# Small results computed in the place of cached keys and states, and stored by one transfer

**Trace summary.** How to read it: one execution, slowest core, us unless ns; L and a number is a source line. 1 busy time by engine, 2 the same in 40 slices (tenths; PEclk the granted TensorE clock), 3 DMA queues, 4 the chain that set the end, 5 groups by cost and what they waited for, 6 DMA issues and landing times.

```text
span 661.1 us, 10973 instructions; the slowest of 8 cores (651.4 to 661.1 us)
## 1 busy us (share of the span) xinstructions
PE 620.0 (94%) x3125; PEld 419.8 (63%) x3125; DVE 563.4 (85%) x821; ACT 487.1 (74%) x699; POOL 26.4 (4%) x54
## 2 busy tenths in 40 slices
PE   2999999899999999889999999999899989999996
PEld 2996888598966666446666666665555555555553
DVE  2988897858798979799999999998888888888896
ACT  4863655556489767898888888887777877787773
POOL 0000000000000000000000000000000000000010
PEclk9999999799999999899999999999999999999998
DMA  8972577339899999999999999999999999999991
GB/s 202 346 268 87 176 248 238 132 127 316 295 262 308 328 338 326 334 352 343 343 344 313 352 346 341 342 331 338 341 338 348 340 339 334 334 345 348 337 333 58
DMA packets 29111, 196.11 MB, mean 297 GB/s; under 512 B 3794, under 2 KB 4314, under 8 KB 5878
## 3 DMA queue, kind: packets, MB, share of 16 engines
q1 hardware_dynamic: 27156, 191.81, 86.3%
q10 hardware_dynamic: 1898, 3.61, 1.8%
HBM read 194.14 MB, written 1.27 MB: 296 GB/s over the span
## 4 chain that ended last, share of the span: by engine, by line
PE 67%; DMA 18%; SPq 4%; DVE 4%; ACT 3%; issue 3%; POOL 0%; DVEq 0%; ACTq 0%; POOLq 0%
PE ps L569 30%; PE ps L573 16%; DMA ring_o<-units 10%; DMA ring_h<-units 5%; PE ps L547 4%; SPq L471 4%; PE ps L544 3%; PE ps L554 2%; ACT w_hi L906 2%; PE ps L552 2%; PE ps L515 2%; DMA x<-x 1%; DMA ring<-units 1%; DVE conv L1587 1%; PE ps L517 1%
## 5 line engine op out<-in xcount | busy, mean ns | idle before, releaser
L1218 DVE TENSOR_TENSOR low_ring<-ring,w_hi 128x1024 fp32r<-128x1024 f32 x162 | 191.4, 1220 | 24.2 <-ACT w_hi L906 23.6
L906 ACT ACTIVATE w_hi<-ring 128x1024 fp32r<-128x1024 f32 x162 | 163.8, 1051 | 61.2 <-DMA ring<-units 27.4
L569 PE MATMUL ps<-w_hi,h_hi 128*70 128x512 f32 x352 | 139.1, 395 | 2.3 <-ACT w_hi L906 2.3
L569 PE MATMUL ps<-w_hi,h_lo 128*70 128x512 f32 x352 | 138.7, 394 | 0.0
L1218 DVE TENSOR_TENSOR low_ring_e<-ring_e,w_hi 128x1024 fp32r<-128x1024 f32 x72 | 84.6, 1220 | 10.8 <-ACT w_hi L906 10.7
L1218 DVE TENSOR_TENSOR low_ring_h<-ring_h,w_hi 128x1024 fp32r<-128x1024 f32 x72 | 84.9, 1220 | 10.2 <-ACT w_hi L906 10.2
L906 ACT ACTIVATE w_hi<-ring_e 128x1024 fp32r<-128x1024 f32 x72 | 72.9, 1055 | 19.2 <-DMA ring_e<-units 9.2
L906 ACT ACTIVATE w_hi<-ring_h 128x1024 fp32r<-128x1024 f32 x72 | 72.2, 1049 | 9.2 <-DMA ring_h<-units 6.4
L569 PE MATMUL ps<-w_hi,gate_hi 128*70 128x512 f32 x176 | 70.6, 401 | 4.2 <-DVE gate_lo L1599 2.2
L569 PEld LDWEIGHTS ps<-w_hi,h_hi 128*70 128x70 f32 x352 | 49.3, 140 | 34.8 <-issue 3.3
L569 PEld LDWEIGHTS ps<-w_hi,h_lo 128*70 128x70 f32 x352 | 49.4, 140 | 32.3 <-issue 0.6
(11 more groups left out here) (322 smaller groups left out, 1022.4 us busy)
## 6 DMA issues: line engine op xcount, KB each, us to landing
ring<-units SPq DMA_DIRECT2D x81, 1024.0 KB, 20.9
ring_e<-units SPq DMA_DIRECT2D x36, 1024.0 KB, 24.1
ring_h<-units SPq DMA_DIRECT2D x36, 1024.0 KB, 26.1
ring_v<-units SPq DMA_DIRECT2D x12, 1024.0 KB, 27.0
ring_o<-units SPq DMA_DIRECT2D x11, 1024.0 KB, 27.2
x<-x SPq DMA_DIRECT2D x3, 1032.0 KB, 13.2
param<-param ACTq DMA_DIRECT2D x1, 1187.0 KB, 10.4
x<-x SPq DMA_DIRECT2D x2, 516.0 KB, 7.5
```

The lines of the kernel that those rows point to most:

```text
L569: pe.matmul(to, tokens(k, part), upper[:, i * cols:(i + 1) * cols], start=(start and part == 0), stop=False, skip_group_check=True)
L906: nc.scalar.activation(split_at(n, half)[0], raw(n)[:, half * HALF:(half + 1) * HALF], ACT.Copy).then_inc(s("w_hi"), 1)
L1218: tt(lower, raw(n)[:, half * HALF:(half + 1) * HALF], upper.bitcast(F32), SUB).then_inc(s("w_lo"), 1)
```

**Starting point.**

| what | value |
|---|---|
| time, median of 2 runs | 664.11 us (662.54 to 665.68) |
| the profiled execution's own time | 662.59 us |
| its span on the slowest core | 661.1 us (cores: 651.4 to 661.1) |
| busy: TensorE, VectorE, ScalarE | 620.0, 563.4, 487.1 us |
| chain that ended last | PE 67%, DMA 18%, SPq 4%, DVE 4%, ACT 3%, issue 3% |
| HBM read, written, mean rate over the span | 194.14 MB, 1.27 MB, 296 GB/s |
| queue of ScalarE's transfers (q10) | 1898 packets, 3.61 MB, 1.8% of 16 engines |

**Task.**

```python
h = rmsnorm(x, norm1)
au, av, bq, bk, bv, cq, ck, cv, co, ci, cf = jnp.split(h @ w_in, IN_OFFSETS, axis=-1)
a_out, a_vrows = chunk_mlp(gelu(au), gelu(av), ...)         # a_vrows: result chunk_v
q, k = rmsnorm(bq, b_q_gain), rmsnorm(bk, b_k_gain)         # k, v: results (kv_out)
b_out = swa_prompt(q, k, v, ...)                            # or swa_sample, with cached keys and values
C = decay * C + einsum('bsh,bshd,bshe->bhde', wc, kc, vc)   # mLSTM state: results c_end, c_new
n = decay * n + einsum('bsh,bshd->bhd', wc, kc)             # n_new, and the last column of c_end
x += concat(a_out, b_out, c_out) @ w_out
f, new_buf = conv_ffn(rmsnorm(x, norm2), w_up, ffn_conv_w, ffn_conv_b, w_down, conv_buf)
x += f                                                      # result y; new_buf: result tail
```

**Change tried.**

`c_new` and `n_new` are computed in the place of `c_state` and `n_state`, `c_end` is written over `k_cache`, and `chunk_v` into `causal`, all inside `param`, whose fields are reordered so that these lie side by side. One store of the stretch from `k_cache` to `n_state` (128 x 584 floats) takes the place of four stores. It is issued behind ScalarE's last work on the feed-forward part, ahead of the store of `tail`. The store of keys and values (`kv_out`) moves from the step `scores1` into the step `v_own`. The wait for all stores ahead of the feed-forward part stays, and now covers `m_out` and `kv_out` alone. The host takes the results from the one array.

```diff
-                         ("causal", NT), ("k_cache", 2 * P), ("v_cache", 2 * P), ("c_state", 2 * P), ("n_state", 2)])
+                         ("v_cache", 2 * P), ("k_cache", 2 * P), ("causal", NT), ("c_state", 2 * P), ("n_state", 2)])
+SMALL_N = 2 * P + NT + 2 * P + 2
+SMALL_C, SMALL_V, SMALL_NEW = 0, 2 * P + 2, 2 * P + NT
...
-    c_new = r_x.take("c_new", [P, 2, P])
-    n_new = r_x.take("n_new", [P, 2])
...
-    c_end = r_x.take("c_end", [P, 2, P + 1])
...
-    chunk_v = sb.take("chunk_v", [P, 4])
...
+    c_new, n_new = c_state, n_state
+    small_out = param[:, PARAM["k_cache"][0]:PARAM["n_state"][1]]
+    c_end = small_out[:, SMALL_C:SMALL_C + 2 * (P + 1)].rearrange("p (a e) -> p a e", a=2)
+    chunk_v = small_out[:, SMALL_V:SMALL_V + 4]
...
                 nc.scalar.activation(c_end[:, 1, :], ps[:, 4, 0:P + 1], ACT.Copy).then_inc(s("c_end_read"), 1)
-                act.wait_ge(s("c_end_read"), 1)
-                store(act, io["c_end"], c_end[:])
-                store(act, io["c_new"], c_new[:])
-                store(act, io["n_new"], n_new[:])
...
             if name == "v_own":
                 act.wait_ge(s("v_own"), 1)
+                act.wait_ge(s("k_ready"), 1)
+                store(act, io["kv_out"], bkv[:])
                 act.wait_ge(s("vz_zero"), 1)
...
-                if i:
-                    store(act, io["kv_out"], bkv[:])
...
-            if name == "chunk_v":
-                act.wait_ge(s("chunk_v"), 1)
-                store(act, io["chunk_v"], chunk_v[:])
...
         act.wait_ge(s("stored"), stored[0])
-        step("chunk_v")
...
+        act.wait_ge(s("c_end_read"), 1)
+        act.wait_ge(s("chunk_v"), 1)
+        store(act, io["small_out"], small_out)
         act.wait_ge(s("tail"), NG)
         store(act, io["tail"], tail[:])
```

More of the change, by code:

```diff
@@ L1545, in step @@
                 link(o)
-                tt(chunk_v[:], ps[:, 6, 4 * NT:4 * NT + 4], par("g_av"), MULT).then_inc(s("chunk_v"), 1)
+                tt(chunk_v, ps[:, 6, 4 * NT:4 * NT + 4], par("g_av"), MULT).then_inc(s("chunk_v"), 1)
                 tt(mix[:, 0:4, :], mix[:, 0:4, :], au[:], MULT).then_inc(s("mix_a"), 1)
@@ L1663, in build_program @@
               "x_tok": [NT, D]}
-    outs = {"y": [NT, D], "kv_out": [P, 2, NS], "c_end": [P, 2, P + 1], "c_new": [P, 2, P], "n_new": [P, 2],
-            "m_out": [4, 2], "tail": [P, FC, 2, 5], "chunk_v": [P, 4]}
+    outs = {"y": [NT, D], "kv_out": [P, 2, NS], "small_out": [P, SMALL_N], "m_out": [4, 2], "tail": [P, FC, 2, 5]}
     io = {n: nc.dram_tensor(n, shape, F32, kind="ExternalInput").ap() for n, shape in shapes.items()}
@@ L1807 @@
     kv_s = np.stack([q["kv_out"][:, :, SS] for q in r]).transpose(2, 0, 1).reshape(2, 1, CORES, 1, 2, 64)
-    end = last["c_end"].reshape(2, 64, 2, P + 1).transpose(2, 0, 1, 3).reshape(4, 64, P + 1)
+    end = last["small_out"][:, SMALL_C:SMALL_C + 2 * (P + 1)].reshape(2, 64, 2, P + 1).transpose(2, 0, 1, 3).reshape(4, 64, P + 1)
     c_prompt, n_prompt = end[None, None, :, :, 0:P], end[None, None, :, :, P]
-    c_sample = np.stack([q["c_new"].transpose(1, 0, 2).reshape(4, 64, P) for q in r])[None]
-    n_sample = np.stack([q["n_new"].T.reshape(4, 64) for q in r])[None]
+    new = np.stack([q["small_out"][:, SMALL_NEW:SMALL_N] for q in r])
+    c_sample = new[:, :, 0:2 * P].reshape(CORES, P, 2, P).transpose(0, 2, 1, 3).reshape(1, CORES, 4, 64, P)
+    n_sample = new[:, :, 2 * P:].transpose(0, 2, 1).reshape(1, CORES, 4, 64)
     m_prompt = last["m_out"][:, 0][None, None]
@@ L1820 @@
     conv_sample = np.stack([conv_rows(q["tail"], 3) for q in r])[None]
-    chunk_v = np.stack([q["chunk_v"].T.reshape(1, 512) for q in r])[None]
+    chunk_v = np.stack([q["small_out"][:, SMALL_V:SMALL_V + 4].T.reshape(1, 512) for q in r])[None]
     outs = (y_prompt, y_sample, kv[0], kv[1], kv_s[0], kv_s[1], c_prompt, n_prompt, m_prompt, c_sample, n_sample, m_sample,
```

**Outcome.** The edit saved 1.1% of the run time.

| what | before | after |
|---|---|---|
| time, median | 662.51 us (10 runs, 659.98 to 665.68) | 654.73 us (11 runs, 652.93 to 657.04) |
| ratio, 95% interval | | 0.9888 [0.9868, 0.9909] |
| the profiled execution's own time | 662.59 us | 654.02 us |
| its span, slowest core; all cores | 661.1 us; 651.4 to 661.1 | 652.4 us; 644.8 to 652.4 |

The change makes the kernel 1.1% faster, 7.4 us (662.51 x 0.0112). The forecast was 0.8 us.

The account below looks back on a forecast made before the run. The prediction took the weight stream and the TensorE products using it up, side by side, to set the end. From 664.1 us it subtracted 0.8 us for store bytes, all else zero: 663.3 us, range 659.8 to 666.0 us.

Parts of the forecast that it names:

- stores were priced by their bytes: Weight stream from about 180 us: removing four stores, 260 KB at 341 GB/s, saves 0.8 us if transfers are the limit.
- The stream sets the end: From about 180 us: the weight stream and the products using it up, side by side, set the end; the change touches neither.
- ScalarE's issues cost nothing: At 180 to 182 us: three store issues, 1.7 us together, counted zero because a TensorE product ended the next w_hi.
- The earlier store of keys and values costs and brings nothing: Ahead of the own values' copies: one issue of up to 0.72 us, counted zero because w_hi also waits for TensorE.
- The store at the end is free: At about 647 us, ahead of tail: 292 KB should land before y is issued 9 us later; counted zero.
- The way to slower that the prediction named: At the end: y waits 2.0 us for 292 KB at 150 GB/s, plus a 0.6 us issue; about 666.7 us.

**Why the prediction was right or wrong.**

It forecast 663.3 us (659.8 to 666.0), a gain of 0.8 us; the kernel took 654.73 us against 662.51, a ratio of 0.9888 [0.9868, 0.9909], or 7.4 us less. It started from 664.1 us, the median of two runs; ten runs give 662.51, so 1.6 us of the distance to the forecast time lie in the start.

**The main cause.** The kernel before stored two tiny results, `n_new` (128 rows of 8 B) and `chunk_v` (128 rows of 16 B), as contiguous blocks of 1 and 2 KB in the middle of the saturated weight stream, at about 181 and 220 us. Put back alone into the changed kernel, these 3 KB took the gain away (ratio to before 0.998 [0.9929, 1.0032]), and the weight stream lost 2.3 us and 0.9 us more around them than without them (time lost is what its bytes fall short of 340 GB/s). The same packets from the same places of the program, but written 2336 B apart, left the gain in place (0.9867 [0.9845, 0.9889]).

**The step that failed: stores were priced by their bytes.** The prediction said that the four stores' 260 KB at the stream's 341 GB/s are worth 0.8 us. For the two large stores that is about right: `c_end` and `c_new` put back alone cost the stream 0.9 us and kept the ratio at 0.9885. For the two small ones it is not: 3 KB, by bytes 0.01 us, cost 3.2 us. A DMA rate of 268 GB/s from 180 to 200 us, at a DMA share of 1.00, stood in the profile beside 341 GB/s later, and was taken as given. (340 - 268) x 20 us is 1.4 MB, or 4.2 us, five times what the stores' bytes explain; that gap was the sign, and the view of the DMA in short slices shows it before any run.

**The stream sets the end: right, and more firmly than it was put.** The prediction gave the stores' bytes a price only "if the transfers are the limit", beside a busy TensorE. They are: 60 MB of weights are there 5.5 us earlier than before (245.1 against 250.6 us), and 191 MB still 5.4 us earlier, and the slowest core's TensorE, which lacked work for 4.4 us between 400 and 520 us before, lacks none there after.

**ScalarE's issues cost nothing: right.** Three issues of 1.7 us together stood ahead of a rounding of weights that waited for TensorE 2.01 us; without them it waits 1.76 us. With two of them back (`c_end` and `c_new`), the time kept its gain (0.9885).

**The earlier store of keys and values costs and brings nothing: right, as far as the runs tell.** With it back in its old place the ratio was 0.9858 [0.9763, 0.9952], and 60 MB of weights were there at 245.5 us, against 245.1.

**The store at the end is free: right.** It was issued at 639.1 us, its last packet ended at 641.0, and `y` went out at 647.9. From the last weight load to the end of a core it takes 12.5 us, against 13.1 before (medians of the cores). The way to slower that the prediction named, `y` waiting 2.0 us for the store's 292 KB, did not happen.

**The range.** It came from the spread of two times and one price. A stretch where the rate fell by a fifth and whose reason was not known should have widened it towards faster by the 4.2 us that it lacked. The lower end would then have been 655.6 us, still above the 654.73 us measured, as the start was 1.6 us too high.

What is not settled. Of the 7.4 us, the stream's lead explains 5.4 to 5.6, and 0.6 lie behind the last weight load; the rest, 1.2 to 1.4 us, was not traced, and single executions of the kernel after spread over 4 us. Close and distant tiny stores were each compared with the kernel before on their own chip, not with each other on one. How far apart the pieces must be wasn't tried. What holds the stream up stays open; it is not only the storing core's own engines and queue, since cores were held up several microseconds ahead of the first packet of their own tiny store.

The Trainium skill, "DMA: Bandwidth & Descriptors", section "Specifications", puts the least size for full rate at 512 B, below which the engine reads, changes and writes back. By size alone both placements of the tiny stores would cost the same; the traces show 3.9 us of loss from 180 to 200 us with the pieces side by side, against 2.0 with the pieces apart. That such changes to neighbouring bytes have to wait for one another would fit this, but no run here shows such a reading back.

**What to carry to other kernels.**

In a stretch where the DMA share is 1.0, compare the GB/s with the best stretch of the same stream; a gap larger than the bytes of the other transfers has a cause to look for, and the slices of the DMA view around each small transfer show it. A low busy digit in such a slice need not mean idle engines: a packet's whole time stands in the slice where it starts, so a digit also falls behind packets that take long. Results of a few bytes per partition should not be stored as a dense block while a stream runs: put them beside larger results in one row per partition, or store them when the stream is nearly over. The delay of a saturated stream was still there at its end here, 5.5 us at 60 MB and 5.4 us at 191 MB, however far away the engine that waited for it.

**What was not expected of the hardware.**

128 writes of 8 B into 1 KB held up a core's whole stream for about 2 us, while the records of these packets are 0.009 us each. The cost shows in the packets beside them. With the tiny results stored side by side, sixteen weight packets of 8192 B on core 3 took 1.6 to 2.8 us each; with the pieces 2336 B apart none of that core took over 1.5 us from 178 to 198 us. While the store of 8 B pieces was under way, a weight packet took 0.57 us in the mean (median of the cores; 0.39 to 0.68), against 0.42 us with the pieces apart and 0.38 us in the stream from 300 to 600 us.

The hold-up was not confined to the core whose tiny packets were under way. With the tiny results stored side by side, core 1's stream fell to 52 GB/s from 181 to 182 us and core 5's to 65, and the first tiny packets of both went out at 186.3 us; those of the cores 0 and 4 were under way from 178.2 and 177.6 us, each core timed from its own first instruction. That the neighbour's store held them up is read from these times alone.

In the kernel before, while its three stores in mid-stream were under way on core 3 (15.2 us), its engines ended 430 packets of the store queue and 423 packets of weights, nearly one for one. The Trainium skill, "DMA: Bandwidth & Descriptors", section "Queues, rings and completion order", says that an engine takes its queues in turn, a packet at a time; this trace agrees. By the records' own lengths (0.031 us in the mean) the stores took 430 x 0.031 / 16 = 0.8 us of the 16 engines, against the 3.4 us that the stream lost from 180 to 200 us beyond the loss without them.
